# Block attention: queries and memory's keys in the wide form, and three weight tiles' rests on GpSimd

**Profiler page.** The page is one execution under the profiler, slowest core; times in us unless marked ns, Lnnn a source line. Parts: engine busy times, 40 slices in busy tenths (PEclk is TensorE's granted clock), DMA queues, the critical chain, the costliest instruction groups (busy, mean ns, idle before and its releaser), DMA issues.

```text
span 1230.6 us, 18136 instructions
## 1 busy us (share of the span) xinstructions
PE 1223.9 (99%) x7434; PEld 1093.0 (89%) x7434; DVE 937.8 (76%) x1310; ACT 663.9 (54%) x883; POOL 32.9 (3%) x23
## 2 busy tenths in 40 slices
PE   9999999999999999999999999999999999999998
PEld 8888889978888888888898888889998898888887
DVE  7887766869777858988778777669968667877744
ACT  6666544556655544446556555454655555555532
POOL 0000000000000000540000000000000000000000
PEclk9999999999999999999999999999999999999999
DMA  8565665235455673556346555644445534555560
GB/s 319 200 216 180 226 206 171 72 136 199 177 184 192 209 229 111 194 186 220 123 161 215 202 177 195 215 168 162 148 145 184 185 137 145 200 202 177 199 208 35
DMA packets 52114, 221.74 MB, mean 180 GB/s; under 512 B 4640, under 2 KB 6976, under 8 KB 31552
## 3 DMA queue, kind: packets, MB, share of 16 engines
q1 hardware_dynamic: 51744, 220.32, 51.8%
q10 hardware_dynamic: 288, 0.27, 0.1%
HBM read 219.52 MB, written 1.05 MB: 179 GB/s over the span
## 4 chain that ended last, share of the span: by engine, by line
PE 93%; DVE 4%; issue 1%; ACT 1%; DMA 0%; SPq 0%; DVEq 0%; ACTq 0%
PE bank L428 40%; PE bank L486 17%; PE bank L448 8%; PE bank L432 7%; PE bank L473 5%; PE bank L442 4%; PE bank L531 2%; PE bank L823 2%; DVE wt L1365 1%; PE bank L508 1%; PE bank L534 1%; PE bank L858 1%; PE bank L513 1%; PE bank L841 0%; DMA raw<-weights 0%
## 5 line engine op out<-in xcount | busy, mean ns | idle before, releaser
L1365 DVE TENSOR_TENSOR wt<-raw,wt 128x2048 fp32r<-128x2048 f32 x202 | 464.2, 2300 | 68.0 <-ACT wt L988 67.6
L988 ACT ACTIVATE wt<-raw 128x2048 fp32r<-128x2048 f32 x202 | 385.8, 1910 | 114.7 <-PE bank L432 62.4
L428 PE MATMUL bank<-xn,wt 128*128 128x512 f32 x1280 | 311.7, 393 | 0.0
L428 PEld LDWEIGHTS bank<-xn,wt 128*128 128x128 f32 x1280 | 235.3, 188 | 47.1 <-issue 1.1
L428 PE MATMUL bank<-h,wt 128*128 128x512 f32 x1004 | 244.3, 392 | 0.0
L428 PEld LDWEIGHTS bank<-h,wt 128*128 128x128 f32 x1004 | 183.0, 188 | 34.6 <-issue 0.4
L486 PEld LDWEIGHTS bank<-xn,wt 128*128 128x128 f32 x1360 | 174.0, 191 | 7.6 <-DVE wt L1365 1.6
L486 PE MATMUL bank<-xn,wt 128*128 128x256 f32 x1360 | 177.4, 283 | 0.3 <-DVE wt L1365 0.2
L1485 DVE TENSOR_TENSOR scratch<-bank,rest 128x512 f32<-128x512 f32 x98 | 67.7, 691 | 86.2 <-ACT rest L1000 86.1
L1075 ACT ACTIVATE h<-scratch 128x256 fp32r<-128x256 f32 x88 | 36.8, 418 | 156.9 <-DVE scratch L1525 156.9
L448 PE MATMUL bank<-xn,wt 128*128 128x512 f32 x432 | 103.2, 391 | 0.0
(11 more groups left out here) (237 smaller groups left out, 1142.1 us busy)
## 6 DMA issues: line engine op xcount, KB each, us to landing
raw<-weights SPq DMA_DIRECT2D x158, 1024.0 KB, 4.9
raw<-weights SPq DMA_DIRECT2D x86, 512.0 KB, 4.9
raw<-weights SPq DMA_DIRECT2D x12, 256.0 KB, 4.7
k_t<-mem_t SPq DMA_DIRECT2D x2, 1024.0 KB, 7.0
raw<-weights SPq DMA_DIRECT2D x8, 128.0 KB, 4.1
out_t<-work SPq DMA_DIRECT2D x4, 256.0 KB, 2.3
x<-x_t SPq DMA_DIRECT2D x3, 256.0 KB, 5.2
v_s<-fourier SPq DMA_DIRECT2D x2, 256.0 KB, 5.4
```

What stands on the lines that cost most here:

```text
L428: return pe.matmul(out, hi, a.rearrange("p a s -> p (a s)"), start=first, stop=False, skip_group_check=True)
L988: act.activation(wt[t % RING][:, 0], raw[t % RING][:], ACT.Copy).then_inc(weight_hi, 1)
L1365: dve.tensor_tensor(wt[t % RING][:, 1], raw[t % RING][:], wt[t % RING][:, 0].bitcast(F32), ALU.subtract).then_inc(weight_lo, 1)
```

**Old kernel.**

| | us |
|---|---|
| median of 3 runs | 1233.29 |
| profiled execution's time | 1232.41 |
| its span | 1230.6 |
| TensorE busy | 1223.9 (99%) |
| VectorE busy | 937.8 (76%) |
| ScalarE busy | 663.9 (54%) |
| GpSimd busy | 32.9 (3%) |
| 842 to 870 us: TensorE / VectorE / ScalarE busy, of 28.00 | 28.00 / 27.25 / 11.91 |
| 870 to 922 us: TensorE / VectorE / ScalarE busy, of 52.00 | 52.00 / 41.41 / 28.16 |
| a rest of a weight tile on VectorE, mean in 838 to 932 | 2.28 |
| an addition of two halves of banks on VectorE (128x512), mean | 0.69 |

**Task.**

```python
k, v = jnp.split(rms_norm_2(x, kv_norm) @ w_kv, 2, axis=-1)     # shared_kv, rope on k
q = apply_partial_rope((h @ w_q).reshape(...), cos, sin)         # moba_attention, 8 heads of 128
s_own = jnp.einsum("bhqd,bhkd->bhqk", q_c, k_own) * scale        # causal, one block of 256
p = jax.nn.softmax(s_own, axis=-1)
o = jnp.einsum("bhqk,bhkd->bhqd", p, v_own) @ w_o
k, v = jnp.split(mem_n @ w_kv, 2, axis=-1)                       # memory's keys of the next layer
```

**Modification.** Queries and memory's keys of this phase take the wide form, so their banks' second halves are copied out by ScalarE and added by VectorE, which now also tells that the banks are empty. GpSimd writes the rests of tiles 4, 7 and 10 (q1, v1 and v2) and counts them on a semaphore of its own; VectorE skips them. All who waited for a rest ask `rest_of_tile` which count to wait for.

```diff
-NARROW = ("w_in", "moba")
+def narrow_tile(name, j):
+    return name == "w_in" or name == "moba" and MOBA[j][0] in "kv"
...
-        _by = "copied_out" if _name == "moba" and MOBA[_j][0] in "qv" else "drained"
+        _by = "copied_out" if _name == "moba" and MOBA[_j][0] == "v" else "drained"
...
-        if _name not in NARROW:
+        if not narrow_tile(_name, _j):
             REST[_name, _j] = len(RESTS)
             RESTS.append((_name, _j))
...
+GPSIMD_RESTS = [FIRST["moba"] + j for j in (4, 7, 10)]
+
+
+def rest_count(t):
+    return t + 1 - sum(p <= t for p in GPSIMD_RESTS)
...
+        gpsimd_lo = sem("gpsimd_lo")
+
+        def rest_of_tile(t):
+            return (gpsimd_lo, GPSIMD_RESTS.index(t) + 1) if t in GPSIMD_RESTS else (weight_lo, rest_count(t))
...
-                    sp.wait_ge(weight_lo, t - RING + 1)
+                    sp.wait_ge(*rest_of_tile(t - RING))
                     sp.dma_start(raw[t % RING][:], weights[t]).then_inc(landed[t % RING], 16)
...
             conv()
+            for t in GPSIMD_RESTS:
+                pool.wait_ge(weight_hi, t + 1)
+                pool.tensor_tensor(wt[t % RING][:, 1], raw[t % RING][:], wt[t % RING][:, 0].bitcast(F32),
+                                   ALU.subtract).then_inc(gpsimd_lo, 1)
...
-                        pe.wait_ge(weight_lo, t + 1)
+                        pe.wait_ge(*rest_of_tile(t))
...
-                if kind == "moba":
+                if kind == "moba" and what == "v":
                     src = pair_banks(kind, j)
-                    if what == "q":
-                        act.wait_ge(tile_done, FIRST[kind] + j + 1)
-                        act.activation(q_t[:, pair(i), :], src[:, :, 0:S], ACT.Copy).then_inc(copied_out, 1)
-                    elif what == "v":
...
+                elif narrow_tile(kind, j):
+                    return
                 elif what != "v":
                     rest(kind, j)
...
             def split(t):
-                if t >= TILES:
+                if t >= TILES or t in GPSIMD_RESTS:
                     return
                 dve.wait_ge(weight_hi, t + 1)
```

More of the change, by code:

```diff
@@ L369, in down_tiles @@
                     slot = (t0 + i) % RING
-                    sp.wait_ge(weight_lo, t0 + i - RING + 1)
+                    sp.wait_ge(*rest_of_tile(t0 + i - RING))
                     for half, (d, u) in enumerate(DOWN_HALVES[2 * i:2 * i + 2]):
@@ L662, in turned_run @@
                     blocks = [(at + m, k, bank[:, 2 * PAIR[name, 2 * d + m // 2] + m % 2, :]) for at, k in rows for m in range(4)]
-                    pe.wait_ge(weight_lo, t0 + i + 1)
+                    pe.wait_ge(*rest_of_tile(t0 + i))
                     for at, k, out in blocks:
@@ L753, in part @@
                 if what == "v":
-                    value_tile(t, out, src, ks=ks, beside=more.get("beside", {}), narrow=kind in NARROW)
+                    value_tile(t, out, src, ks=ks, beside=more.get("beside", {}), narrow=narrow_tile(kind, j))
                 else:
-                    square_tile(t, out, src, ks=ks, narrow=kind in NARROW, **more)
+                    square_tile(t, out, src, ks=ks, narrow=narrow_tile(kind, j), **more)
             def pieces(kind, n, i, ready):
@@ L1008, in rest_part @@
                 what, i = PARTS[kind][j]
-                if kind == "moba":
+                if kind == "moba" and what == "v":
                     src = pair_banks(kind, j)
-                    if what == "q":
-                        act.wait_ge(tile_done, FIRST[kind] + j + 1)
-                        act.activation(q_t[:, pair(i), :], src[:, :, 0:S], ACT.Copy).then_inc(copied_out, 1)
-                    elif what == "v":
[L1015 to L1019, removed]
+                    act.wait_ge(tile_done, FIRST[kind] + j + 1)
+                    act.wait_ge(factor, SPREAD_AT["mix1"])
+                    for n in range(NT):
+                        e = act.activation(v_s[:, n, 2 * P * i:2 * P * (i + 1)], src[:, n, 0:S], ACT.Copy, scale=col_x[:, n:n + 1])
+                    e.then_inc(copied_out, 1)
+                elif narrow_tile(kind, j):
+                    return
                 elif what != "v":
@@ L1491, in scaled @@
             def scaled(name, j, dst, r):
-                if name in NARROW:
+                if narrow_tile(name, j):
                     dve.wait_ge(tile_done, FIRST[name] + j + 1)
```

**Predicted.** TensorE alone was taken to bound the block-attention stretch: six wide tiles at 0.19 us save 1.1 us, VectorE's relief buys nothing, and GpSimd may cost up to a few tenths. Expected 1232.3 us, a gain of about 1 us, range 1230.8 to 1235.0.

**After the run.** Slower: a run takes 0.83% more time than it did.

The kernel takes 1243.16 us (median of 5 runs, 1242.51 to 1243.94) against 1232.50 us for the kernel before on the same chip: a ratio of 1.0083, 95% interval 1.0073 to 1.0094. It is slower by about 10.6 us. Nearly all of it is lost in the block-attention phase: from the first matmul of q0 to the first matmul of the third output tile the profile before shows 82.09 us (844.98 to 927.07), the profile after 91.81 us (845.37 to 937.18). That is 9.7 of the 10.1 us between the two spans; the other 0.4 us lie ahead of the phase, where nothing was changed.

The account below looks back on a forecast made before the run.

Parts of the forecast that it names:

- TensorE alone bounds this phase.: Block attention, 842 to 922 us: TensorE busy for all 28.00 and 52.00 us, waits there being matmuls end to end.
- no matmul waits today: Block attention: no matmul waits for VectorE, so relieving VectorE by some 2.7 us buys no time by itself.
- A wide tile saves 0.19 us of TensorE, six save 1.1 us.: First pass of four query and two memory key tiles: 3.65 us wide against 3.84 narrow, 1.1 us in all.
- VectorE gives up three rests and takes on six additions, so it comes out ahead by 2.7 us, and that is worth nothing.: VectorE in block attention: three rests of 2.28 us go, six additions of about 0.7 us come; no time gained.
- GpSimd needs 5.2 to 7.8 us for a rest, and tile 7's may be a few tenths late.: GpSimd's 2048-column rests, estimated by columns; tile 7's done at 871.3 to 873.9: no wait to a few tenths.
- The way to slower that was named: GpSimd rests near 20 us each; TensorE waits some 6, 11 and 3 us at three tiles; about 1252 us.
- The 2.46 us for 256 columns: GpSimd's 256-column row, the slow case's pace, putting a rest of a weight tile near 20 us.
- the upper 7.8 us: Upper estimate for a GpSimd rest of 2048 columns, by columns from a 512-column tensor_tensor row of 1.95 us.

**Why the prediction was wrong.**

The forecast was a gain of about 1 us, 1232.3 us with a range of 1230.8 to 1235.0; the kernel takes 1243.16 us, 10.6 us more than before. The main cause: while GpSimd writes a rest of a weight tile, a tensor_scalar of VectorE stands until that rest is done. Three VectorE instructions stood for 3.82, 4.41 and 4.15 us longer than they take elsewhere, each until a GpSimd rest ended. With GpSimd's three rests taken back and all else kept, the time fell to 1234.77 us; with the three rests alone, and no wide form, it was 1240.38 us against 1232.57 us.

Point by point:

- *TensorE alone bounds this phase.* Half right. It was busy for all of the 80 us looked at, but VectorE was busy for 27.25 of the first 28.00 us, and its results come only shortly ahead of their use: in the profile before, the bank of k2 was emptied at 867.29 us for matmuls that start at 870.12. The busy time stood in the table, and the forecast read it as "no matmul waits today" in place of "there is 0.75 us to spare". An engine that is almost full is next on the path.
- *A wide tile saves 0.19 us of TensorE, six save 1.1 us.* Mechanism right, size too large. Measured with the wide form alone, q0 goes from 5.76 to 5.57 us, 0.19 us; but the stretch with memory's two key tiles up to the third output tile shrinks by 0.20 us only (21.42 to 21.22), where two tiles were to give 0.38.
- *VectorE gives up three rests and takes on six additions, so it comes out ahead by 2.7 us, and that is worth nothing.* This is the step that failed. It counted VectorE's own instructions and put what GpSimd does to them at nothing: 12.4 us of holds against 3 x 2.28 = 6.8 us of work saved. The additions alone were not free either: the wide form by itself costs 2.2 us, with a head's output up to 0.97 us late from VectorE.
- *GpSimd needs 5.2 to 7.8 us for a rest, and tile 7's may be a few tenths late.* It took 4.6 us undisturbed, and no rest was late. The way to slower that was named, GpSimd at a third of that pace and TensorE waiting for its rests, didn't come. The 2.46 us for 256 columns that it was priced by, and the 1.95 us for 512 behind the upper 7.8 us, are means over instructions that took very unequal times for the same work (1.43 to 3.49 us and 1.30 to 3.41 us, below), so neither is the pace of GpSimd by itself. The loss came from the other side: not from what waits for GpSimd's rests but from VectorE's own instructions that run into them.
- *What a wait costs.* TensorE stood idle for 6.47 us of the two stretches. After the gaps of 2.52 and 2.27 us its granted clock was 0.77 and 0.79 of 2.4 GHz, a mean that has time at 1.2 GHz in it: the 32 matmuls after the first gap took 5.57 us, not 4.18, and after the second it was 28 matmuls in 4.61 us, not 3.70. So a late VectorE result cost more than its lateness. By the start times of TensorE's rows that is 6.5 us of waiting and some 3.0 us of slower matmuls (875.18 to 880.59 and 899.52 to 906.15, 12.0 us in place of 9.0), of the 9.7 us that the phase lost.

Could it have been seen ahead? The trace before has such collisions. VectorE's rest of a weight tile takes 2.285 us in the median of 202, and 3.010 at most (first fence: minimum, median, maximum in ns). Four rests, one in each pass of the convolution (at 493.11, 509.82, 525.73 and 541.65 us), take 3.00 or 3.01 us, 0.7 us over the median, and each starts while the same GpSimd instruction runs. The last of these pairs, by timeline:

```profile
L1365 DVE TENSOR_TENSOR wt<-raw,wt x202: 2271/2285/3010, 22.7 to 1206.6; 128x2048 fp32r<-128x2048 f32 x101
```

```profile
541.21 1.30 POOL L416 TENSOR_TENSOR scratch<-scratch,r_x 128x512 f32<-128x512 f32 x1 [8.12 <-DVE scratch L1918]
```

```profile
541.65 3.01 DVE L1365 TENSOR_TENSOR wt<-raw,wt 128x2048 fp32r<-128x2048 f32 x1
```

541.21 + 1.30 = 542.51, and 542.51 plus a median rest of 2.29 us is 544.80, near the end at 544.66. GpSimd's own rows of these passes spread as well: its tensor_scalar of 256 columns takes 3.48 us when it starts beside such a rest (at 542.49) and 1.43 us the next time (at 545.95), and a tensor_tensor of 512 columns takes 1.30 to 3.41 us.

```profile
L418 POOL TENSOR_SCALAR x<-x,vec x8: 1427/2455/3488, 493.9 to 546.0; 128x256 f32<-128x256 f32 x8
```

A maximum so far above a tight median, or a mean of such unequal times, was worth a look.

The Trainium skill, SBUF — State Buffer, section "Who interferes with whom", says that VectorE and GpSimd share a pair of SBUF ports, that a VectorE instruction with two SBUF inputs contends with a GpSimd instruction that reads SBUF, that tensor_scalar can take the pair too, in the modes that use both ports and when its operands meet their conditions, and that the one that issues second blocks until the first is done. This case's traces agree: the two-input rests of 3.00 and 3.01 us, the tensor_scalar of 3.98 us, and the reverse, GpSimd's third rest of 6.06 us behind VectorE's at 888.54. The same section says that an instruction with at most one SBUF input, outside the modes that use both ports, doesn't contend, and the tensor_tensor that reads a bank at 841.72 ran beside GpSimd in its usual 0.69 us (842.41 at its end, while GpSimd's rest ran to 846.29).

**What to carry to other kernels.**

Moving work from a nearly full VectorE to an idle GpSimd was no relief here: price such a move as VectorE's next instruction with two SBUF operands, or its next tensor_scalar, standing until the GpSimd instruction ends (3.8 to 4.4 us here). Look first at the second-busiest engine's idle time in the stretch, not only at the one that bounds it: with 0.75 us free in 28, the wide form, which puts six additions of 0.7 us on VectorE in the phase, cost 2.2 us by itself. If GpSimd must work beside VectorE, short instructions bound each hold but multiply them, and half of the loss came back (with each rest cut in eight the kernel took 1237.88 us in place of 1243.16, and 1234.77 without them); a place where VectorE reads banks or waits anyway may be better, which was not tried.

**What the runs showed that was not expected.**

- A hold did not follow the held instruction's size: on 128 x 2 elements, 0.16 us of work, it lasted 3.82 us.
- A rest cut into eight pieces took GpSimd 6.5 to 8.5 us in place of 4.6 to 6.1, and the 24 pieces have a mean of 0.953 us (0.727 to 2.197). Beside the six VectorE instructions of 0.48 us that took 5.32 us together, pieces of 0.92 us alternate with them. That is only a part of it: the shortest piece is still longer than an eighth of 4.6 us, 0.58, so a cost of each further instruction may be in it too, and no run parts the two.
- The granted clock did not fall after every gap: after 1.55 us of waiting, in the run with GpSimd's rests alone, it stayed at 1.00 from 897.60 to 905.00 us, while after 1.82 us in the same run it was 0.76 from 873.80 to 881.00.
